# Inverse in blocks of 32 rows, samples' attention by batch pairs, second conditioning loaded as halves of two slots

**Profiler page.** How to read it: one execution, slowest core, us unless ns; L and a number is a source line. 1 busy time by engine, 2 the same in 40 slices (tenths; PEclk the granted TensorE clock), 3 DMA queues, 4 the chain that set the end, 5 groups by cost and what they waited for, 6 DMA issues and landing times.

```text
span 2021.0 us, 38226 instructions
## 1 busy us (share of the span) xinstructions
PE 1938.3 (96%) x15084; PEld 1820.8 (90%) x15084; DVE 648.6 (32%) x1736; ACT 827.5 (41%) x1365; POOL 1179.8 (58%) x496
## 2 busy tenths in 40 slices
PE   6799989999999989999899899999999999999997
PEld 2399989998888878888799899999999999999997
DVE  1346534543214233132244342221122221122234
ACT  1344336644214242242443465553344443344442
POOL 0176546663433333334587667777777777777773
PEclk7799999999989999999999999999999999999998
DMA  9966334454868887878875445445554445554452
GB/s 392 412 213 208 128 102 145 147 167 126 233 206 239 248 264 209 250 232 257 276 227 170 156 146 167 165 163 166 163 167 165 165 166 166 166 167 166 166 173 89
DMA packets 177856, 390.77 MB, mean 193 GB/s; under 512 B 27522, under 2 KB 101698, under 8 KB 177090
## 3 DMA queue, kind: packets, MB, share of 16 engines
q1 hardware_dynamic: 156592, 370.11, 56.4%
q10 hardware_dynamic: 21138, 18.90, 2.9%
HBM read 380.01 MB, written 8.88 MB: 192 GB/s over the span
## 4 chain that ended last, share of the span: by engine, by line
PE 88%; DMA 6%; ACT 2%; DVE 2%; issue 1%; DVEq 1%; ACTq 0%; POOL 0%; SPq 0%; PEldq 0%; POOLq 0%
PE bank L2167 25%; PE bank L2168 25%; PE bank L2172 25%; DMA raw_a<-in_stream 3%; PE bank L2143 2%; PE bank L2508 1%; PE bank L2516 1%; PE bank L2519 1%; DMA raw_b<-in_stream 1%; DMA raw_c<-in_stream 1%; PE bank L2612 1%; PE bank L2132 1%; PE bank L2591 1%; PE bank L2119 1%; PE bank L2327 0%
## 5 line engine op out<-in xcount | busy, mean ns | idle before, releaser
L701 POOL TENSOR_TENSOR rest_a<-raw_a,hi_a 128x1024 fp32r<-128x1024 f32 x185 | 443.0, 2397 | 451.5 <-ACT hi_a L741 451.5
L2167 PE MATMUL bank<-h_hi,hi_a 128*128 128x288 f32 x1752 | 486.2, 303 | 6.7 <-ACT hi_a L741 5.6
L2168 PE MATMUL bank<-h_lo,hi_a 128*128 128x288 f32 x1752 | 475.2, 297 | 0.0
L2167 PEld LDWEIGHTS bank<-h_hi,hi_a 128*128 128x128 f32 x1752 | 332.5, 190 | 23.0 <-issue 12.8
L741 ACT ACTIVATE hi_a<-raw_a 128x1024 fp32r<-128x1024 f32 x185 | 195.8, 1059 | 363.0 <-PE bank L2172 228.4
L2168 PEld LDWEIGHTS bank<-h_lo,hi_a 128*128 128x128 f32 x1752 | 333.3, 190 | 0.4
L2172 PE MATMUL bank<-h_hi,rest_a 128*128 128x288 f32 x1600 | 244.7, 295 | 0.6 <-POOL rest_a L701 0.4
L2172 PEld LDWEIGHTS bank<-h_hi,rest_a 128*128 128x128 f32 x1600 | 223.5, 189 | 1.5 <-POOL rest_a L701 1.5
L701 POOL TENSOR_TENSOR rest_b<-raw_b,hi_a 128x1024 fp32r<-128x1024 f32 x67 | 161.2, 2406 | 98.6 <-ACT hi_a L741 98.6
L701 POOL TENSOR_TENSOR rest_a<-raw_a,hi_b 128x1024 fp32r<-128x1024 f32 x56 | 134.6, 2404 | 64.7 <-ACT hi_b L741 64.7
L2167 PE MATMUL bank<-h_hi,hi_b 128*128 128x288 f32 x616 | 167.9, 299 | 0.0
(11 more groups left out here) (490 smaller groups left out, 3890.5 us busy)
## 6 DMA issues: line engine op xcount, KB each, us to landing
raw_a<-in_stream SPq DMA_DIRECT2D x396, 512.0 KB, 3.7
raw_b<-in_stream SPq DMA_DIRECT2D x160, 512.0 KB, 3.3
raw_c<-in_stream SPq DMA_DIRECT2D x94, 512.0 KB, 3.3
raw_m<-in_stream SPq DMA_DIRECT2D x34, 512.0 KB, 6.2
st<-in_state ACTq DMA_DIRECT2D x16, 512.0 KB, 6.6
out_state_s<-st ACTq DMA_DIRECT2D x8, 512.0 KB, 6.3
x<-in_x SPq DMA_DIRECT2D x2, 1152.0 KB, 13.7
x<-in_x ACTq DMA_DIRECT2D x2, 1152.0 KB, 6.0
```

The costliest lines, as they stand in the source:

```text
L701: nc.gpsimd.tensor_tensor(rest_in(name, r), raw_of(name, r), w_hi[q].bitcast(f32), ALU.subtract).then_inc(lo_ready, 1)
L2167: MM(banks[c][:, 0:N], w_, hi_of(k), start=(first and k == 0), stop=False)
L2168: ins = MM(banks[c][:, 0:N], w_, lo_of(k), start=False, stop=False)
```

**Starting point.**

| what | value |
|---|---|
| median of 3 runs (2018.81 to 2025.83) | 2021.48 us |
| the profiled execution's own time | 2022.84 us |
| its span in the trace | 2021.0 us |
| TensorE matmul busy | 1938.3 us (96%), 15084 instructions |
| VectorE / ScalarE / GpSimd busy | 648.6 / 827.5 / 1179.8 us |
| TensorE's share of the chain of waits that ended last | 88% |
| DMA's share of that chain | 6% |
| mean granted clock of TensorE | 0.976 |

**Task.**

```python
# conditioning: six rows of D_MODEL per token group (prompt: 1, samples: 8)
ada = jnp.dot(jax.nn.silu(c), p["w_ada"]) + p["b_ada"]      # w_ada: 2048 x 12288
sh1, sc1, gt1, sh2, sc2, gt2 = jnp.split(ada[:, None, :], 6, axis=-1)
h = _rmsnorm(x, p["g_norm1"]) * (1.0 + sc1) + sh1
(qkv_raw, z, a_raw, b_raw, dq, dk, dv, iq, ik, iw, gate_gdn, gate_dsa) = _split_cols(jnp.dot(h, p["w_in"]))
...
# branch A, chunked gated delta rule: a unit lower triangular system for each head and chunk
a_mat = jnp.where(strict, beta[..., :, None] * kk * decay, 0.0)
lhs = a_mat + jnp.eye(C, dtype=f32)
sol = lax.linalg.triangular_solve(lhs, rhs, left_side=True, lower=True, unit_diagonal=True)
...
# branch B, samples: 8 sequences of 4 new tokens, each with its own 256 cached keys
rel = jax.nn.relu(jnp.einsum('bqhd,bkd->bqhk', iq, ik_all))
score = jnp.einsum('bqhk,bqh->bqk', rel, iw * IDX_SCALE)    # then top 65 keys of 260 per query
s = jnp.einsum('bqkgd,bqjkd->bqkgj', qg, k_sel) * (HD ** -0.5)
o = jnp.einsum('bqkgj,bqjkd->bqkgd', softmax(s), v_sel)
...
mix = sigmoid(gate_gdn) * (o_gdn @ w_gdn_out) + sigmoid(gate_dsa) * (o_dsa @ w_dsa_out)
x = x + gt1 * (mix @ w_o)
# then norm, up-projection, causal conv, silu(gate) * value, down-projection, x += gt2 * ffn, final norm
```

**Change tried.** The inverse starts with 32 x 32 blocks on the diagonal: levels 0 to 4 are computed on the four blocks of each matrix in matmuls of 32 rows, 32 columns and 32 moving columns, held packed in tiles of 32 columns; a VectorE step then widens the result to 128 columns with zeros outside the blocks, and levels 5 and 6 run as before. The masks of levels 0 to 4 are made in one multiplication. In the samples' attention the rows are ordered by batch pair; a matmul has the 32 rows of one pair as its stationary operand and writes 32 rows of the bank, two samples of a pair are added up with the other's rows zero, and the masked copies become copies into tiles that are zeroed once. An A slot is loaded as one half of each of two slots (2 KB in a row of a partition) instead of a quarter of each of four (1 KB); a group of A slots has 8 loads instead of 16, so there are 16 groups and 16 turns instead of 8. Constants, tile places and semaphore counts follow from this and are left out.

```diff
 assert FILL.count("A") == NA and FILL.count("D") == ND == len(D_SLOTS)
 KIND = [(k, FILL[:j].count(k)) for j, k in enumerate(FILL)]
-TB = 4
+TB = 2
+AK, AS = KS // TB, KT * TB // KS
 D_AT = [j for j, (k, _) in enumerate(KIND) if k == "D"]
-A_LAST = [j for j, (k, i) in enumerate(KIND) if k == "A" and i % KT == KT - 1]
+A_LAST = [j for j, (k, i) in enumerate(KIND) if k == "A" and i % AS == AS - 1]
...
-            def load_four(r, use, at, k):
+            def load_rows(r, use, at, k):
 
                 sp.wait_ge(raw_free[r], use + 1)
-                sp.dma_start(raw_m[r], A["stream"][ds(at, TB, step=KT // KS), :, k * CT * P:(k + 1) * CT * P].rearrange("s p n -> p s n")).then_inc(raw_in[r], 16)
+                sp.dma_start(raw_m[r].rearrange("p (g k) c -> p g (k c)", g=TB),
+                             A["stream"][ds(at, TB, step=KT // KS), :, k * AK * CT * P:(k + 1) * AK * CT * P].rearrange("s p n -> p s n")).then_inc(raw_in[r], 16)
...
             def mask_q(kv):
 
-                T_(q_m[:, :, :, :], dsa[:, hg_ * kv:hg_ * (kv + 1), SEQ:].unsqueeze(1).to_broadcast([P, DB, hg_, NS]),
-                   maskb.unsqueeze(2).to_broadcast([P, DB, hg_, NS]), ALU.mult)
+                for b in range(2):
+                    CP(q_m[:, b, :].rearrange("p (c h t b) -> p c h t b", c=DB // 2, h=hg_, b=2)[:, :, :, :, b],
+                       dsa[:, hg_ * kv:hg_ * (kv + 1), SEQ:].rearrange("p h (t c b) -> p c h t b", c=DB // 2, b=2)[:, :, :, :, b])
...
             def mask_p(u):
                 dve.wait_ge(X["pt"], u + 1)
-                for g in range(2):
-                    T_(p_tm[:, g, :, :].rearrange("p b (h n) -> p b h n", h=hg_),
-                       bank[5][:, g * P:(g + 1) * P].rearrange("p (h n) -> p h n", h=hg_).unsqueeze(1).to_broadcast([P, DB, hg_, NS]),
-                       maskb.unsqueeze(2).to_broadcast([P, DB, hg_, NS]), ALU.mult)
+                for b in range(2):
+                    CP(p_tm[:, :, b, :].rearrange("p g (j b) -> p g j b", b=2)[:, :, :, b],
+                       bank[5][:, 0:2 * P].rearrange("p (g j b) -> p g j b", g=2, b=2)[:, :, :, b])
...
             def level_mask(l):
 
-                T_(bt[:, l % 2, :, :], ch4(bank[6][:, :]), lev[:, l, :].unsqueeze(1).to_broadcast([P, 4, P]), ALU.mult).then_inc(G["bt"], 1)
+                T_(bt[:, l % 2, :, :], ch4(bank[6][:, :]), lev[:, l - LC, :].unsqueeze(1).to_broadcast([P, 4, P]), ALU.mult).then_inc(G["bt"], 1)
+
+            def small_masks():
+
+                for q in range(0, P, BL):
+                    CP(b_c[q:q + BL, :, :], ch4(bank[6][q:q + BL, :])[:, :, q:q + BL])
+                dve.drain()
+                T_(btc[:, :, :, :], b_c[:, :, :].unsqueeze(1).to_broadcast([P, LC, 4, BL]),
+                   levc.unsqueeze(2).to_broadcast([P, LC, 4, BL]), ALU.mult).then_inc(G["bt"], 1)
+
+            def widen():
+
+                T_(tt[:, :, :].rearrange("p m (q n) -> p m q n", q=P // BL), ttc[:, :, :].unsqueeze(2).to_broadcast([P, 8, P // BL, BL]),
+                   cv["own"].unsqueeze(1).unsqueeze(3).to_broadcast([P, 8, P // BL, BL]), ALU.mult).then_inc(G["t"], 1)
...
                     for m in range(2):
-                        last = T_(tt[:, 4 * m:4 * m + 4, :].rearrange("p (h c) n -> p h c n", h=2),
-                                  ident.unsqueeze(1).unsqueeze(1).to_broadcast([P, 2, 2, P]),
-                                  d0.unsqueeze(3).to_broadcast([P, 2, 2, P]), ALU.mult)
+                        last = T_(ttc[:, 4 * m:4 * m + 4, :].rearrange("p (h c) n -> p h c n", h=2),
+                                  cv["idc"].unsqueeze(1).unsqueeze(1).to_broadcast([P, 2, 2, BL]),
...
-                    level_mask(1)
-                if k in range(4, 2 * LV, 2):
-                    dve.wait_ge(G["pe"], g_pe(u, f"x{k // 2 - 2}"))
-                    level_mask(k // 2)
+                    level_mask(LC)
+                if k == 4:
+                    level_mask(LC + 1)
...
                     for m in range(2 if l < LV - 1 else 1):
-                        tv = tt[:, 4 * m:4 * m + 4, :].rearrange("p c n -> p (c n)")
-                        last = T_(tv, tv, bank[4 + m][:, :], ALU.subtract)
-                    last.then_inc(G["t"], 1)
+                        t_m, w_ = (ttc, 4 * BL) if l < LC else (tt, 4 * P)
+                        tv = t_m[:, 4 * m:4 * m + 4, :].rearrange("p c n -> p (c n)")
+                        last = T_(tv, tv, bank[4 + m][:, 0:w_], ALU.subtract)
+                    if l == LC - 1:
+                        dve.drain()
+                        widen()
+                    else:
+                        last.then_inc(G["t"], 1)
...
-            def cond_four(j, g, k):
+            def cond_rows(j, g, s_):
 
                 r, use = raw_at("mix", j)
-                if k == 0:
+                if s_ == 0:
                     pe.wait_ge(cond_cp, 2 * KT // CT + g + 3)
                 pe.wait_ge(raw_in[r], use * 16 + 16)
-                for q in range(TB):
-                    last = MM(bank[2][32 * q:32 * q + NCP, 0:CT * P], c_f[:, k, :], raw_m[r][:, q, :], start=(k == 0), stop=(k == KT - 1))
+                for q in range(KS):
+                    last = MM(bank[2][32 * q:32 * q + NCP, 0:CT * P], c_f[:, AK * s_ + q // TB, :], raw_m[r][:, AK * (q % TB) + q // TB, :],
+                              start=(s_ == 0), stop=(s_ == AS - 1))
...
                 for hg in range(2):
-                    for q in range(DB // 2):
-                        ins = MM(bank[6 + hg][:, 0:L_S], iqm[:, hg, q, :, :].rearrange("p h n -> p (h n)"), ik_c[:, q, :],
-                                 start=(q == 0), stop=(q == DB // 2 - 1))
+                    for c in range(DB // 2):
+                        ins = MM(bank[6 + hg][NS * c:NS * (c + 1), 0:L_S], iqm[:, hg, NS * c:NS * (c + 1)], ik_c[:, c, :], start=True, stop=True)
                     ins.then_inc(X["sidx"], 1)
...
-                    for b in range(DB):
-                        ins = MM(bank[4][:, 0:L_S], q_m[:, b, :, :].rearrange("p h n -> p (h n)"), kt_c[:, b, u, :],
-                                 start=(b == 0), stop=(b == DB - 1))
+                    for b in range(2):
+                        for c in range(DB // 2):
+                            ins = MM(bank[4][NS * c:NS * (c + 1), 0:L_S], q_m[:, b, NS * c:NS * (c + 1)], kt_c[:, 2 * c + b, u, :],
+                                     start=(b == 0), stop=(b == 1))
...
+                    rows_c = lambda c: slice(NS * c, NS * (c + 1))
                     for g in range(2):
-                        for b in range(DB):
-                            MM(bank[6][:, 0:P], p_tm[:, g, b, :], v_c[:, b, g, u * HD:(u + 1) * HD], start=(g == 0 and b == 0), stop=False)
-                    ins = MM(bank[6][:, 0:P], pn_t[:, :], vtok_s[:, u * HD:(u + 1) * HD], start=False, stop=True)
+                        for b in range(2):
+                            for c in range(DB // 2):
+                                MM(bank[6][rows_c(c), 0:P], p_tm[:, g, b, rows_c(c)], v_c[:, 2 * c + b, g, u * HD:(u + 1) * HD],
+                                   start=(g == 0 and b == 0), stop=False)
+                    for c in range(DB // 2):
+                        ins = MM(bank[6][rows_c(c), 0:P], pn_t[:, rows_c(c)], vtok_s[:, u * HD:(u + 1) * HD], start=False, stop=True)
...
-                for c in range(1 if u < KV else 2):
-                    ins = tr(bank[7][:, c * P:(c + 1) * P], o_n[:, c, :], P)
+                if u < KV:
+                    for h in range(QH // KV):
+                        ins = MM(bank[7][:, NS * h:NS * (h + 1)], o_n[:, 0, :],
+                                 ident.rearrange("p (c h t b) -> p h t c b", h=QH // KV, t=TS, b=2)[:, h, :, :, :], start=True, stop=True)
+                else:
+                    for c in range(2):
+                        ins = tr(bank[7][:, c * P:(c + 1) * P], o_n[:, c, :], P)
...
                 if k in range(2, 2 + 2 * LV, 2):
                     l = (k - 2) // 2
                     pe.wait_ge(G["t"], (LV + 1) * u + l + 1)
-                    pe.wait_ge(G["bt"], LV * u + l + 1)
+                    pe.wait_ge(G["bt"], 3 * u + max(1, l - LC + 2))
                     for ch in range(4):
-                        ins = MM(blk(3, ch), bt[:, l % 2, ch, :], tt[:, 4 + ch, :], start=True, stop=True)
+                        if l < LC:
+                            for q in range(0, P, BL):
+                                ins = MM(sub(3, q, ch), btc[q:q + BL, l, ch, :], ttc[q:q + BL, 4 + ch, :], start=True, stop=True)
+                        else:
+                            ins = MM(blk(3, ch), bt[:, l % 2, ch, :], tt[:, 4 + ch, :], start=True, stop=True)
                     ins.then_inc(G["pe"], 1)
                 if k in range(3, 3 + 2 * LV, 2):
                     l = (k - 3) // 2
                     pe.wait_ge(G["xs"], LV * u + l + 1)
                     if l == 0:
-                        pe.wait_ge(G["bt"], LV * u + 2)
```

(104 more changed lines are left out.)

**Predicted.** The prediction took TensorE to bound the kernel where the change acts. It summed 13 (attention) + 11 (inverse) + 5 (loads) - 4 (turns) = 25 us off, giving 1996 us, between 1970 and 2021.

**After the run.** Run time went down by 1.7%.

The changed kernel takes 1988.7 us (median, 1985.2 to 1991.6) against 2021.8 us: 0.9834 of the time before, 95% interval 0.9811 to 0.9858, thus 33 us less. The span of its profiled execution is 1983.5 us against 2021.0; that execution is the fastest of the four (1985.2 us), so that the traces differ by some 4 us more than the medians do.

The account below looks back on a forecast made before the run.

Parts of the forecast that it names:

- the inverse: Levels 0 to 4 of four pairs: 96 instructions a level instead of 24, 65 us down to 54, 11 us off.
- The attention: Samples' attention: cheaper score, index and value instructions and a shorter wait for VectorE's masked copies take 13 us off.
- The wait for VectorE's masked copies: Samples' attention: the value instructions' 6.6 us wait for these copies shrinks by about 2 us.
- The price of a small instruction: Inverse, levels 0 to 4: an instruction with 32 columns adds an estimated 28 ns; break-even at 34 ns.
- The prediction's way to end slower: Inverse: a small instruction adds 55 ns, so 106 us instead of 65, time about 2041 us; chance of slower 0.08.
- What counts is TensorE's time: Mixed stretch: TensorE busy 142.5 of 150 and 149.0 of 156 us, DMA queues at 0.80 to 0.83, so TensorE bounds.
- The loads: Two stretches: longer pieces ease the DMA and give back 5 of the 14.6 us in which TensorE idles.
- The turns: Eight more turns at 0.55 us each (4.4 us for 8 before) add 4 us.

**Why the prediction came near, and which of its steps failed.**

The forecast was 1996 us, 25 us less than before; it came to 1988.7 us, 33 us less. The direction and the range held, but two terms of the sum and the picture of the bound behind them were off. That the sum came near is in part luck: for the inverse 11 us were forecast and it gave 9 by itself, but only because a price twice too high met a saving of which a quarter reached the end.

**The main cause.** The blocked inverse takes 37 us off the busy time of its groups of TensorE instructions (87.5 to 50.7 us, in the mixed stage), the attention by pairs takes 13 us off its stretch, and the longer pieces of the weight loads let more of the inverse's saving reach the end. By timed runs that add one part after the other, the inverse alone gives 9 us (0.9956 of the time before), the attention by pairs 14 more (0.9888), and the pieces of 2 KB another 11 (0.9834). The same pieces alone, in the kernel before, give 5 us (0.9974). In the traces, over the stretch from the start of the mixed stage to the second norm, the inverse is worth 14.5 us with pieces of 1 KB and 21.9 us with pieces of 2 KB; by the timed runs it is 9 and about 15 (an estimate: 28 us between the kernel with the longer pieces alone and the changed one, less 13 for the attention).

**The attention: right.** 13 us were forecast and its stretch became 13.1 us shorter (91.5 to 78.4). The shape with 256 moving columns on four column groups was a good stand-in for the scores: their instructions add 69 ns, estimated at 70. The value instructions, with 128 columns, add 47 where 70 was taken; that makes the gains of the groups and the wait some 15 us (an estimate from the groups' busy times), of which the stretch shows 13.1. The wait for VectorE's masked copies shrank by 1.8 us, estimated at 2.

**The price of a small instruction: mis-sized.** The prediction took 28 ns for an instruction on a 32 x 32 block, so 11 us for the inverse; it adds 14.5 ns, so the term would have been 37 us. With the four blocks of the diagonal in turn, consecutive matmuls sit on other rows and columns of the array. When the loops were swapped so that four in a row use the same block, an instruction added 28 ns and the kernel became about 10 us slower (0.9882 of the time before). The estimate happened to be the price of one block at a time. The prediction's way to end slower, 55 ns an instruction, is ruled out by this; its sum was also wrong, as 41 us more for the inverse and 14 less for the other terms give 2048 us and not 2041, and its 137 ns for an instruction of X are 138 by the row (31.0 us for 224). The Trainium skill, page "TensorEngine Tiling (Array Packing)", section "Key Properties", says that different tiles load weights and multiply in parallel; the trace agrees, 14.5 ns side by side against 28 ns one after the other. The same page, section "Instruction Overhead", gives a matmul on TRN2 an overhead of about 60 cycles, which at 2.4 GHz is 25 ns (an estimate from that page); an instruction with side-by-side blocks lies below it, and a float32 matmul, which is two instructions in the trace, at 29 ns.

**"What counts is TensorE's time": incomplete.** The step read the DMA engines' share of 0.80 to 0.83 as slack, so that a us off TensorE's work is a us off the time. The share is a mean; a load still has to land before a slot can be split, and it starts only when one of a few buffers comes free. With the inverse alone, TensorE's idle time in the stretch rose from 26.3 to 35.5 us, its wait for the split of a slot from 3.8 to 7.3 us, and the part of the loads into the first raw buffer in the chain of waits from 3.5 to 7.7%. Its busy time fell by 23.7 us and not by 37. Behind a wait the granted clock often fell to 0.50 (1.2 GHz) for a few us; the missing clock (one less the granted clock, added up over the stretch) is 18.8 us with the inverse alone, against 10.2 before. In the changed kernel, with pieces of 2 KB, the idle time is 27.9 us and the missing clock 11.9. So with the inverse alone 37 us of saved work gave 14.5 us in the trace and 9 us in the timed runs.

**The loads: right sign, wrong place and size.** 5 us were forecast as a share of the idle time that the kernel before showed, with 4 us taken back by the turns, 1 us net. Net they gave 5 us in the kernel before and 11 us once TensorE was faster. What pays is the length of the pieces: the changed kernel, with its groups and turns but with pieces of 1 KB, took 0.9897 of the time before instead of 0.9834, and a load landed in 6.1 instead of 5.1 us. In the traces more of that loss is TensorE at a lower clock (8.9 us more busy time) than waiting (6.2 us). The Trainium skill, page "DMA: Bandwidth & Descriptors", section "Specifications", sets 512 B as the least transfer for line rate; here, in a queue that also reads pieces of 4 KB, 1 KB was still dearer than 2 KB, and the measurement decides.

**The turns: right.** 4 us were forecast for the eight more small matmul groups that turn the sums of the conditioning; TensorE's busy time in them rose from 4.4 to 8.4 us.

What stays open: the timed differences between these kernels have intervals of about 0.3%, so the split of the 33 us is known to some 6 us a part. That the longer pieces give more with the faster inverse (11 against 5 us) lies within these intervals; the traces point the same way, but each is one execution. Of the 37 us, some 5 show neither as idle time nor as missing clock: the groups overlap with their neighbours, and part of what a group gives up is work that another covers anyway (an estimate from 23.7 us of busy time and 8 us of clock). That waits bring the clock down is read from the order of events, and no run tests it alone. With the loops of the small matmuls swapped, two of the six stretches at a lower clock had no idle time shortly before them, so waits are not its only cause.

**What to carry to other kernels.**

A busy engine that waits rarely may be just slower than its data: before pricing a saving at full value, ask whether the loads would keep up with the faster engine, and read the time of a load to landing and the number of buffers, not only the DMA share. A wait can cost more than its length: look at the granted clock right behind it. Cutting small matmuls to blocks paid more here when consecutive ones sat on different rows and columns of the array; order the loops so that they do. Changes that each give little alone can belong together: here the faster inverse alone gave 9 us and the longer pieces alone 5, and both seem to give more together, though the timed runs leave that just within their noise.

**What the runs showed of the hardware that was not expected.**

A float32 instruction with 32 x 32 weights and 32 moving columns adds 14.5 ns when four blocks of the diagonal take turns and 28 ns on one block in a row, though its own duration is 194 ns in both orders. A load of 512 KB in pieces of 1 KB landed in 6.1 us and in pieces of 2 KB in 5.1 us, with about a quarter of the DMA engines' time unused (shares of 0.76 and 0.72). In the kernel with the inverse alone, TensorE was idle for 2.7 us and then ran at a granted clock that fell to 0.50 before it came back a few us later; over the stretch from the mixed stage to the second norm the missing clock adds up to 18.8 us there, against 11.9 in the changed kernel.
